# The gate and z projections dealt out anew over the slots of a state-space scan

### Which function is being tuned?

```python
proj = h @ lp['w_in']
z, xbc, dt_f, dt_b, q, k, v, g_a, g_b = jnp.split(proj, idx, axis=-1)
...
y_f, s_f = ssd_scan(xs, dt_f, lp['a_log_f'], bm, cm, init_f)
y_b, s_b = ssd_scan(fl(xs), fl(dt_b), lp['a_log_b'], fl(bm), fl(cm), init_b)
y = y_f + fl(y_b) + lp['d_skip'][:, None] * xs
y = rmsnorm(y.reshape(bsz, t, SSD_D_INNER) * jax.nn.silu(z), lp['ssd_norm_w'])
y_a = y @ lp['w_ssd_out']
...
merged = jax.nn.sigmoid(g_a) * y_a + jax.nn.sigmoid(g_b) * y_b2
```

### What was edited?

The order of the 16 units begins with a gate unit and ends with two z units and then two gate units. Slot 0 takes four pieces, all ahead of the scan work; slots 1 to 4 take 2, 2, 2 and 3; slots 5 to 35 take three in two slots, slots 36 to 39 five in four, slots 40 to 45 one each. A z piece is not taken before the slot in which its staging tile comes free. The last two pieces (the last gate tile) run in the next stage, ahead of its first transposes; the loading and splitting of its second weight unit, and the loading of its fourth, move behind that. The PSUM tile of the gate comes first among the scan's PSUM tiles. The host packs the weight stream in the new order.

```diff
@@ -71,6 +71,11 @@
...
 N_UNITS = U_EXP + N_EXP
+
+
+ZG_UNITS = ["g0", "z0", "z1", "g1", "z2", "g2", "z3", "g3", "z4", "g4", "z5", "g5", "z6", "z7", "g6", "g7"]
+Z_UNIT = {u: int(k[1]) for u, k in enumerate(ZG_UNITS) if k[0] == "z"}
+G_UNIT = {u: int(k[1]) for u, k in enumerate(ZG_UNITS) if k[0] == "g"}
 
@@ -1163,6 +1168,7 @@
...
     st = sb("s_st", [P, NT, 2, XW])
+    gst = [sb(f"s_gst{i}", [P, 2, TH]) for i in range(2)]
     pv = [sb(f"s_pv{i}", [P, 4, 2, XW]) for i in range(2)]
@@ -1170,10 +1176,10 @@
...
     dsk = sb("s_dsk", [P, HEADS])
-    zst = [sb(f"s_zst{i}", [P, NT, UC]) for i in range(2)]; gst = [sb(f"s_gst{i}", [P, 2, TH]) for i in range(2)]
+    zst = [sb(f"s_zst{i}", [P, NT, UC]) for i in range(2)]
+    ps_g = pb("s_pg", [P, 2, 512])
     ps_z = pb("s_pz", [P, UC]); ps_tr = pb("s_ptr", [P, XW + NS]); ps_scores = pb("s_psc", [P, 512]); ps_so = pb("s_pso", [P, 2, XW])
     ps_st = pb("s_pst", [P, 2, XW]); ps_y = pb("s_py", [P, XW])
-    ps_g = pb("s_pg", [P, 2, 512])
     ps_sc = ps_scores[:, 0:P]
@@ -1196,24 +1202,30 @@
...
 
-    PIECES = [(u, i) for u in range(N_ZG) for i in range(NT if u % 2 == 0 else 4)]
+    PIECES = [(u, i) for u in range(N_ZG) for i in range(NT if u in Z_UNIT else 4)]
+    KEPT = 2
+
+    def not_before(u, i):
+
+        return NT * (Z_UNIT[u] - 2) + i + 8 if u in Z_UNIT and Z_UNIT[u] >= 2 else 0
 
     def pieces_by(q):
-        last = len(PIECES) - 4
-        if q < 0:
-            return 0
-        return (q + 1) * last // STEPS if q < STEPS else last + min(4, q - STEPS)
+        if q <= 4:
+            return (0, 4, 6, 8, 10, 13)[q + 1]
+        wanted = 13 + 3 * (q - 4) // 2 if q <= 35 else min(59 + 5 * (q - 35) // 4, 64) if q < STEPS else 64 + (q - STEPS + 1)
+        held = [n for n, piece in enumerate(PIECES) if not_before(*piece) > q]
+        return min([wanted, len(PIECES) - KEPT] + held)
 
...
 
-        return [u for u, i in pieces_of(q) if i == (NT - 1 if u % 2 == 0 else 3)]
-
-    def split_point(items):
-
-        return (len(items) + 1) // 2
+        return [u for u, i in pieces_of(q) if i == (NT - 1 if u in Z_UNIT else 3)]
+
+    def split_point(q):
+
+        return 4 if q == 0 else (len(pieces_of(q)) + 1) // 2
 
@@ -1261,11 +1273,12 @@
...
         def store_piece(u, i):
-            if u % 2 and i % 2:
-                m = u // 2 * 2 + i // 2
+            if u in G_UNIT and i % 2:
+                m = G_UNIT[u] * 2 + i // 2
                 sp.wait_ge(g_copied, m + 1)
...
 
+        K.last_gate_store = lambda sp: store_piece(*PIECES[-1])
         load_group(0)
@@ -1294,7 +1307,7 @@
...
         for s in range(2):
-            sp.wait_ge(g_out[s], GROUPS * 16)
+            sp.wait_ge(g_out[s], GROUPS * 16 - 16 * s)
         K.leave(sp)
@@ -1399,8 +1412,8 @@
...
             wh, wl = (x[s][:, :].rearrange("p (k c) -> p k c", k=KD) for x in (K.whi, K.wlo))
-            if s == 0:
-                n, tc = u // 2 * NT + i, slice(i * P, (i + 1) * P)
+            if u in Z_UNIT:
+                n, tc = Z_UNIT[u] * NT + i, slice(i * P, (i + 1) * P)
                 if n:
@@ -1409,7 +1422,7 @@
...
                 m, half = i // 2, i % 2
-                n = u // 2 * 2 + m
+                n = G_UNIT[u] * 2 + m
                 if half == 0 and n:
@@ -1427,7 +1440,7 @@
...
                 pe.wait_ge(K.yb_evicted, 4 * (N_AT - 1))
-            for u, i in todo[:split_point(todo)]:
+            for u, i in todo[:split_point(q)]:
                 piece(u, i)
@@ -1439,8 +1452,14 @@
...
                 transposes(a)
-            for u, i in todo[split_point(todo):]:
+            for u, i in todo[split_point(q):]:
                 piece(u, i)
+
+        def last_products(pe):
+            for u, i in PIECES[-KEPT:]:
+                piece(u, i)
+
+        K.last_gate_products = last_products
         K.leave(pe)
@@ -1481,11 +1500,11 @@
...
         def evacuate(u, i):
-            if u % 2 == 0:
-                n = u // 2 * NT + i
+            if u in Z_UNIT:
+                n = Z_UNIT[u] * NT + i
                 act.wait_ge(z_mm, n + 1)
-                z = zst[u // 2 % 2]
-                if u >= 4:
+                z = zst[Z_UNIT[u] % 2]
+                if Z_UNIT[u] >= 2:
                     f = n - 2 * NT
@@ -1495,7 +1514,7 @@
...
             elif i % 2:
-                n = u // 2 * 2 + i // 2
+                n = G_UNIT[u] * 2 + i // 2
                 act.wait_ge(g_mm, n + 1)
@@ -1522,10 +1541,16 @@
...
                 token_major(a)
-            for u, i in todo[split_point(todo):]:
+            for u, i in todo[split_point(q):]:
                 evacuate(u, i)
...
                 S.hi(act, U_ZG + u + 2, u % 2)
+
+        def last_gate(act):
+            for u, i in PIECES[-KEPT:]:
+                evacuate(u, i)
+
+        K.last_gate = last_gate
         K.leave(act)
@@ -1588,6 +1613,8 @@
...
 
+    K.gates_taken, K.last_gate_out = g_copied, g_out[1]
+
 
@@ -1651,9 +1678,11 @@
...
         rows(2)
-        S.load(sp, U_SO + 3, 1)
+        K.last_gate_store(sp)
         for g in range(3, GROUPS):
             rows(g)
+            if g == 4:
+                S.load(sp, U_SO + 3, 1)
         block_dmas(0, 0)
@@ -1663,6 +1692,8 @@
...
                 sp.wait_ge(added, c + 1)
+                if c + 2 == 3:
+                    sp.wait_ge(K.last_gate_out, 16 * GROUPS)
                 block_dmas(c + 2, c % 2)
@@ -1706,9 +1737,11 @@
...
 
+        K.last_gate_products(pe)
         transposes(0)
...
         transposes(1)
+        pe.wait_ge(K.gates_taken, 2 * GROUPS)
         for kk in range(NK):
@@ -1762,6 +1795,7 @@
...
             nc.scalar.activation(diag[:, t, :], K.ident[:, :], ACT.Copy, scale=ss[:, t:t + 1]).then_inc(diag_done, 1)
+        K.last_gate(act)
         act.wait_ge(w_in, 16)
@@ -1769,6 +1803,8 @@
...
             high(k)
+            if k == 3:
+                S.hi(act, U_SO + 1, 1)
             if k == 12:
@@ -1807,7 +1843,11 @@
...
         for k in range(NK):
+            if k == 12:
+                dve.wait_ge(K.last_gate_out, 16 * GROUPS)
             low(k)
+            if k == 4:
+                S.lo(dve, U_SO + 1, 1)
             if k == 14:
@@ -2947,7 +2987,8 @@
...
     at = pack_units(a["w_attn_out"][0])
-    zg = np.stack([pack_units(z), np.concatenate([pack_units(ga), pack_units(gb)])], 1).reshape(16, P, 2048)
+    zg = {"z": pack_units(z), "g": np.concatenate([pack_units(ga), pack_units(gb)])}
+    zg = np.stack([zg[k[0]][int(k[1])] for k in ZG_UNITS])
     ssd = np.stack([pack_units(xs), pack_units(np.stack([bc.reshape(D, 8, P), cc.reshape(D, 8, P)], 2).reshape(D, 2048))], 1).reshape(16, P, 2048)
```

### What does the profiler show before the change?

The page is one execution under the profiler, slowest core; times in us unless marked ns, Lnnn a source line. Parts: engine busy times, 40 slices in busy tenths (PEclk is TensorE's granted clock), DMA queues, the critical chain, the costliest instruction groups (busy, mean ns, idle before and its releaser), DMA issues.

```text
span 2655.1 us, 38230 instructions
## 1 busy us (share of the span) xinstructions
PE 2458.8 (93%) x14858; PEld 2160.3 (81%) x14858; DVE 2071.0 (78%) x3567; ACT 1123.1 (42%) x1907; POOL 790.4 (30%) x543
## 2 busy tenths in 40 slices
PE   5889999998989988997998887999999999999997
PEld 4778888897778777996886786888888888788886
DVE  3667777733767674434999796999999999999999
ACT  4335565634656654214434682333333233223333
POOL 0000000003555550100343583443333434343431
PEclk9999999999999998998999998999999999999998
DMA  7421122235555455332213489999999999999996
GB/s 306 178 102 69 68 88 68 88 129 183 138 195 156 139 144 180 138 122 103 78 57 119 154 234 397 417 417 417 413 418 416 417 414 416 405 407 417 418 407 248
DMA packets 177670, 642.59 MB, mean 242 GB/s; under 512 B 15600, under 2 KB 84304, under 8 KB 117072
## 3 DMA queue, kind: packets, MB, share of 16 engines
q1 hardware_dynamic: 125680, 341.24, 34.6%
q0 software_dynamic: 36864, 268.45, 24.6%
q10 hardware_dynamic: 14944, 30.44, 4.4%
HBM read 580.23 MB, written 59.72 MB: 241 GB/s over the span
## 4 chain that ended last, share of the span: by engine, by line
PE 70%; DVE 18%; DMA 5%; issue 3%; ACT 3%; POOL 0%; SPq 0%; DVEq 0%; ACTq 0%; PEld 0%; PEldq 0%; POOLq 0%
PE c_pp L896 8%; PE p_py L2608 4%; PE p_py L2610 4%; PE p_py L2609 4%; PE p_pa L2591 4%; PE p_pa L2593 4%; PE p_pa L2592 4%; PE o_ps L1703 4%; PE e_ps L2408 4%; PE s_pg L1420 3%; PE p_py L2622 2%; DMA w_raw<-in_w_stream 2%; PE g_ps L1104 2%; DVE p_uv L2729 2%; DVE merged L2746 2%
## 5 line engine op out<-in xcount | busy, mean ns | idle before, releaser
L2573 POOL DMA_INDIRECT p_uv<-in_uv_rows,merged x256 | 397.8, 1554 | 618.4 <-DVE merged L2746 557.9
L2591 PE MATMUL p_pa<-h2D,w_hi 128*128 128x384 f32 x896 | 317.9, 355 | 20.1 <-DVE w_lo L2700 19.9
L2746 DVE SCALAR_TENSOR_TENSOR merged<-p_uv,p_sw,merged 128x1024 f32<-128x1024 f32 x256 | 328.6, 1284 | 8.2 <-DVE p_sw L2736 1.1
L2729 DVE CUSTOM_DVE_ANT_0 p_uv<-p_uv,merged 128x1024 f32<-128x1024 f32 x256 | 308.1, 1219 | 11.0 <-DMA p_uv<-in_uv_rows,merged 11.0
L2593 PE MATMUL p_pa<-h2D,w_lo 128*128 128x384 f32 x896 | 302.2, 337 | 0.0
L2592 PE MATMUL p_pa<-h2D,w_hi 128*128 128x384 f32 x896 | 302.2, 337 | 0.0
L2642 ACT ACTIVATE w_hi<-w_raw 128x2048 fp32r<-128x2048 f32 x110 | 210.4, 1913 | 152.4 <-PE p_py L2610 94.1
L2700 DVE TENSOR_TENSOR w_lo<-w_raw,w_hi 128x2048 fp32r<-128x2048 f32 x110 | 251.7, 2288 | 22.3 <-ACT w_hi L2642 22.0
L2608 PE MATMUL p_py<-w_hi,p_wh 128*128 128x512 f32 x672 | 265.6, 395 | 1.9 <-DVE w_lo L2700 1.9
L2610 PE MATMUL p_py<-w_hi,p_wl 128*128 128x512 f32 x672 | 265.3, 395 | 0.0
L2609 PE MATMUL p_py<-w_lo,p_wh 128*128 128x512 f32 x672 | 265.1, 394 | 0.0
(11 more groups left out here) (409 smaller groups left out, 5867.4 us busy)
## 6 DMA issues: line engine op xcount, KB each, us to landing
w_raw<-in_w_stream SPq DMA_DIRECT2D x174, 1024.0 KB
g_pairs<-e_st SPq DMA_DIRECT2D x5, 4096.0 KB, 16.9
p_g<-g_pairs SPq DMA_DIRECT2D x64, 320.0 KB
s_sums<-sum_rows ACTq DMA_DIRECT2D x38, 512.0 KB, 5.2
t_ada<-in_w_ada SPq DMA_DIRECT2D x16, 1024.0 KB, 7.1
xc_dram<-c_xc SPq DMA_DIRECT2D x8, 1284.0 KB, 5.4
p_ve<-in_v_early SPq DMA_DIRECT2D x8, 1024.0 KB, 13.1
r_ur<-in_u_early ACTq DMA_DIRECT2D x14, 512.0 KB, 3.7
```

Source lines behind the costliest of these rows:

```text
L2573: nc.gpsimd.indirect_dma_start(uv[:, k % RING, :], None, K.uv_rows, bass.IndirectOffsetOnAxis(K.sidx[:, t, c:c + 1], 0)).then_inc(K.gather ...
L2591: nc.tensor.matmul(ps_a[m][:, :], wh[:, k, cols], K.h2D[0][:, k, :], start=k == 0, stop=False)
L2729: nc.vector.tensor_tensor_reduce(uv[:, b, 0:D], uv[:, b, 0:D], K.hrow[:, t, :], 1.0, 0.0, ALU.mult, ALU.add, sa[:, at:at + 1]).then_inc(do ...
L2746: nc.vector.scalar_tensor_tensor(ys[:, t, :], uv[:, b, D:2 * D], sw[:, at:at + 1], ys[:, t, :], ALU.mult, ALU.add).then_inc(v_done, 1)
```

### How fast was the old version?

| | |
|---|---|
| Time, median of three runs | 2654.79 us (2651.77 to 2656.08) |
| The profiled execution | 2656.86 us, span 2655.1 us |
| TensorE busy over the span | 2458.8 us (93%) |
| VectorE busy over the span | 2071.0 us (78%) |
| Scan stage, 600 to 1013 us: TensorE busy | 363.29 us of 413 |
| Scan stage: VectorE, ScalarE, GpSimd busy | 273.43, 237.80, 206.30 us |
| Gate products (line 1420) | from 624.8 to 1001.2 us |
| Wait of the gate's first copy to SBUF for TensorE (line 1502) | 23.3 us in 10 waits |

### Did it help?

Slower: a run takes 0.72% more time than it did.

The changed kernel takes 2674.68 us in the median of six runs (2670.17 to 2679.28); the kernel before, beside it, 2654.94 us (2651.49 to 2662.91). The ratio is 1.0072, with a 95% interval of 1.0053 to 1.0092: 19.7 us slower. The profiled execution has a span of 2677.5 us, 22.4 us above that of before, and nearly all of it is there before the next stage's first product.

What follows compares the result with a forecast made beforehand. TensorE was taken to bound the scan: 26 us saved in the full slots, against 19.5 us of costs elsewhere, with about 1 us back from a warmer clock, made 7.5 us faster, 2647 us, range 2638 to 2658.

Steps and rivals of the forecast that it cites:

- What a piece taken out of the full slots returns: Slots 5 to 39: nine pieces leave, 29 us of TensorE work; at busy share 0.91, 26 us saved.
- the way to the other side: One-piece full slots bound by VectorE's chain: 1.5 us returned a piece, not 2.9; 13.5 us saved, 18.5 spent, 2660 us.
- a warmer clock at both ends: Start and end of the stage: a higher granted clock (0.62 in the first stretch before) returns about 1 us.
- The start: Before slot 1: 6.5 us lost, 3.4 us of gate pieces sticking out plus some 3 us for a late low half.
- the low half of the weights of z unit 0: Start: VectorE makes it only after the first chunk's weighting, 2.28 us behind copy and weighting; some 3 us net lost.
- The wait for the first load: Start: TensorE's 7.9 us wait takes four gate pieces (14.1 us) for one z piece, 11.3 us more; 3.4 us stick out.
- two more pieces: Slots 1 to 4: they take two pieces more than before, costing 6 us.
- The last gate tile ahead of the out-projection: Next stage's start: 7 us of work while the first y rows load, in a 9.4 us wait; costs 2.5 us.
- the weight halves behind that tile: Out-projection: weight halves now split among its transposes cost 1 us more.
- The tail: Last two slots: a gate piece more each, 7 us, half of it into TensorE's idle time; costs 3.5 us.

### Why was the prediction wrong?

It forecast 2647 us, 7.5 us faster; the kernel is 19.7 us slower.

**What a piece taken out of the full slots returns: the step that failed.** The full slots are 5 to 39; a piece is 24 products of a projection, which TensorE does between the products of the scan. The prediction took TensorE's busy share in these slots, 0.91, as the part of a removed piece that counts, so that nine pieces, 29 us, would return 26 us. They returned 2.0 us: the full slots went from 327.3 to 325.2 us. That is the main cause of the outcome: of the 30 us between the forecast and the difference of the two traces, 24 are here. With two pieces in a slot TensorE has work enough to cover VectorE's chain (up to five operations to finish a chunk, then the weighting, which scales the rows for the next states); with one it waits for the weighted rows at the slot's end, 28.6 us in 15 waits where it had been 16.9 us in 10. Two runs show it apart from the rest of the change. With nine pieces cut to a fraction in the kernel before, 23 us of products by the same prices, it took 2647.0 us against 2655.0 us: 8 us returned. And with eight pieces run twice in the changed kernel, 24.7 us of work more, it took 2668.3 us against 2674.7 us, no slower at all, and the waits behind the repeated pieces were gone. A busy share says how much of the time an engine works on the average of one- and two-piece slots; it does not say that the next piece less shortens the slot. The prediction named this as the way to the other side, with 1.5 us returned a piece and 2660 us at the end; in the two traces it was 0.2 us a piece.

**The clock, which the prediction counted as a gain.** It put 1 us on a warmer clock at both ends. In the full slots the mean granted clock fell from 0.98 to 0.95. The trace's clock records put it at 1.2 instead of 2.4 GHz for 10 us of that stretch before and 34 us after; each fall that the trace shows there after the change comes within about 1 us of the end of a wait of 2.0 to 3.6 us. At half rate that is 12 us lost, as much as the waits for the weighted rows themselves grew (11.7 us). With the eight pieces repeated it was 14 us, and the clock 0.98. The Trainium skill, "TensorE: Matmul & The Clock Gate", section "What's actually happening", says that "the default state is throttled, and activity releases the throttle"; these traces agree, and they show it for an engine that was 88% busy over the stretch (285.80 of 325.2 us).

**The start: one term under-sized.** The prediction put the start and the first five slots at 12.5 us; they cost 15.6 us. Within that it put the low half of the weights of z unit 0, which VectorE now makes late, at some 3 us net. The wait for the first load (7.9 us) was filled, but another of 6.07 us opened for that low half, behind a weighting of 2.91 us, and the clock was at 1.2 GHz for 6.8 us from there on. With the low half made ahead of the first chunk's weighting the kernel took 2668.0 us, 6.6 us less, and its start was 8.4 us shorter in the trace. So this term was nearer 8 us than 3. The rest of the start then cost 7.7 us more than in the kernel before, less than the 9.5 us forecast for it. The prediction's 6 us for "two more pieces" in slots 1 to 4 was a misreading: nine z pieces stand there in place of four z and three gate pieces, by its own prices 3.5 us.

**The end, in part not seen.** The last gate tile ahead of the out-projection cost 2.8 us to the first product (2.5 forecast; the tile itself took 9.21 us instead of 7, in part at 1.2 GHz), and the rest of the program, with the weight halves behind that tile, 2.1 us (1 forecast). What the prediction did not see is the hand-over between the stages: the next 1 MB weight load is now issued 2.4 us ahead of the last y store (the scanned rows that the next stage reads back), in the same queue, the store lands after 5.66 us and the hand-over takes 5.92 us instead of 2.35. With the load issued behind the stores the hand-over took 2.44 us, and the kernel 2669.9 us. The Trainium skill, "DMA: Bandwidth & Descriptors", section "Queues, rings and completion order", says that descriptors of one such queue are consumed in ring order on each DMA engine; the 6.0 us of a y store behind the load and 2.2 us without it agree.

**The tail, over-sized.** Two more gate pieces in the last slots (six in slots 40 to 45, where the kernel before has four in 41 to 44) were to cost 3.5 us; those slots took 0.4 us more (46.4 to 46.8 us). There TensorE does wait, and pieces are nearly free.

Left open is what makes VectorE's chain long. With one addition of it left out, the changed kernel gained 3.6 us and the kernel before 2.8 us, each against the kernel before that ran beside it; that is well under what was expected if the chain alone sets the slots, and not clear of the runs' spread. In one slot of the changed kernel an addition of 256 columns took 1.92 us, beside a mask operation of GpSimd that ran from 866.99 to 869.38 us; undisturbed ones take 0.43 us. The Trainium skill, "SBUF — State Buffer", section "SBUF: two separate sides", says that VectorE, in an operation with two inputs in SBUF, and GpSimd, in one that reads SBUF, need a shared port pair that one of them holds for a whole instruction; the 1.92 us fits that, but no run here took the mask away.

### What carries over to other kernels?

An engine that is 91% busy on average may still not bind the next unit of work: compare, slot by slot, its work with the longest chain through the other engines, and price a removed piece only in slots where the work is longer. Filler work between dependent steps is worth keeping where the engine would wait otherwise, above all on TensorE: eight of the nine waits of 2.0 to 3.6 us in the changed kernel's full slots, 21 us, were followed by time at 1.2 GHz, 34 us in all, which loses up to another 17 us. When work moves into another stretch, follow also the transfers that its end releases: here a 1 MB load issued just ahead of a 128 KB store on the path held that store up.

### What did the runs show of the hardware?

More work made the stage faster: with 192 more products in the full slots of the changed kernel these were 6 us shorter. The products, 24.7 us of them, filled waits (idle time went from 39.4 to 21.3 us) and the granted clock stayed at 2.4 GHz for longer (mean 0.98 instead of 0.95), so that busy time rose by 12.4 us only. And a 128 KB store landed after 2.2 us or after 6.0 us, by whether a 1 MB load in its queue was issued just ahead of it.
